# The order of the products in a weight job: high weights first, low weights last

## The diff under test

Each job loops over the input tiles twice: first the two products with the high weight of each tile, then the product with the low weight of each tile. At its start it waits for the rounding of its slot (`hi_done`) and no longer for the split (`lo_done`); the wait for the split stands between the two loops. The waits for input tiles and the statistic stay in the first loop. The gated mixer jobs, which call `product` twice, get the same order within each call.

```diff
             def job(s, hi, lo, ks=range(KT), ready=None, n=S, stat=False):
 
-                pe.wait_ge(lo_done[s], c.next(f"lo{s}"))
+                low = c.next(f"lo{s}")
+                pe.wait_ge(hi_done[s], low - 1)
                 pe.wait_ge(evac[s], c.take(f"evac{s}"))
-                product(s, s, hi, lo, ks, ready, n, stat).then_inc(job_done[s], c.up(f"job{s}"))
-
-            def product(s, bank, hi, lo, ks, ready=None, n=S, stat=False):
+                product(s, s, hi, lo, low, ks, ready, n, stat).then_inc(job_done[s], c.up(f"job{s}"))
+
+            def product(s, bank, hi, lo, low, ks, ready=None, n=S, stat=False):
                 for k in ks:
                     if ready:
                         pe.wait_ge(ready[0], ready[1] + (k + 1))
                     w = slice(k * P, k * P + P)
                     pe.matmul(ps[bank][:, 0:n], w_hi[:, s, w], hi[:, k, 0:n], start=k == ks[0], stop=False)
-                    pe.matmul(ps[bank][:, 0:n], w_lo[:, s, w], hi[:, k, 0:n], start=False, stop=False)
-                    last = pe.matmul(ps[bank][:, 0:n], w_hi[:, s, w], lo[:, k, 0:n], start=False, stop=k == ks[-1])
+                    pe.matmul(ps[bank][:, 0:n], w_hi[:, s, w], lo[:, k, 0:n], start=False, stop=False)
                     if stat == "tiles":
...
                     elif stat and k == 3:
                         statistic(n)
+                pe.wait_ge(lo_done[s], low)
+                for k in ks:
+                    w = slice(k * P, k * P + P)
+                    last = pe.matmul(ps[bank][:, 0:n], w_lo[:, s, w], hi[:, k, 0:n], start=False, stop=k == ks[-1])
                 return last
...
                     for s in range(2):
-                        pe.wait_ge(lo_done[s], c.next(f"lo{s}"))
+                        low = c.next(f"lo{s}")
+                        pe.wait_ge(hi_done[s], low - 1)
                         pe.wait_ge(evac[s], c.take(f"evac{s}"))
                         if s == 0:
                             pe.wait_ge(m_ready, c.now("m") + 5)
-                        product(s, 2 + s, m_hi, m_lo, range(1))
-                        product(s, s, m_hi, m_lo, range(1, 5)).then_inc(job_done[s], c.up(f"job{s}"))
+                        product(s, 2 + s, m_hi, m_lo, low, range(1))
+                        product(s, s, m_hi, m_lo, low, range(1, 5)).then_inc(job_done[s], c.up(f"job{s}"))
```

## The program it belongs to

```python
for l in range(DEPTH):
    x = x + 0.5 * swiglu(rmsnorm(x, g_ffn1[l]), w_ffn1_gate[l], w_ffn1_up[l], w_ffn1_down[l])
    u = rmsnorm(x, g_mix[l])
    p = u @ w_in[l]
    ...
    gates = jax.nn.sigmoid(u @ w_gate[l] + b_gate[l]).reshape(Bsz, S, N_BRANCHES, D)
    merged = gates[:, :, 0] * y_a + gates[:, :, 1] * y_b + gates[:, :, 2] * y_c
    x = x + merged @ w_out[l]
    x = x + 0.5 * swiglu(rmsnorm(x, g_ffn2[l]), w_ffn2_gate[l], w_ffn2_up[l], w_ffn2_down[l])
```

## Baseline

| | us |
|---|---|
| median of 3 runs | 3919.85 |
| lowest and highest run | 3910.45, 3925.37 |
| span of the profiled execution | 3912.7 |
| TensorE busy (share of the span) | 3614.0 (92%) |
| GpSimd busy | 1371.3 (35%) |
| VectorE busy | 1663.7 (43%) |
| ScalarE busy | 1250.4 (32%) |

### Its profile

The page is one execution under the profiler, slowest core; times in us unless marked ns, Lnnn a source line. Parts: engine busy times, 40 slices in busy tenths (PEclk is TensorE's granted clock), DMA queues, the critical chain, the costliest instruction groups (busy, mean ns, idle before and its releaser), DMA issues.

```text
span 3912.7 us, 48749 instructions
## 1 busy us (share of the span) xinstructions
PE 3614.0 (92%) x16759; PEld 2934.3 (75%) x16759; DVE 1663.7 (43%) x2199; ACT 1250.4 (32%) x1772; POOL 1371.3 (35%) x564
## 2 busy tenths in 40 slices
PE   8999998989999999999988999998879877779997
PEld 6887875678888788878756878885668866557886
DVE  4224135546422533242354552335666665334225
ACT  4223123543322422232345332224551012223222
POOL 3445420244444444443112444443110004224443
PEclk9999998999999999999989999998998988889999
DMA  3223310122222322232111322222110002112222
GB/s 112 96 97 118 98 65 25 60 92 96 91 97 97 103 96 97 96 122 84 38 52 60 109 89 97 96 97 86 44 54 1 1 28 92 53 54 86 96 97 91
DMA packets 86866, 309.56 MB, mean 79 GB/s; under 512 B 9775, under 2 KB 11825, under 8 KB 86244
## 3 DMA queue, kind: packets, MB, share of 16 engines
q1 hardware_dynamic: 82512, 297.96, 22.6%
q10 hardware_dynamic: 4244, 10.14, 0.9%
HBM read 305.89 MB, written 2.17 MB: 79 GB/s over the span
## 4 chain that ended last, share of the span: by engine, by line
PE 84%; DVE 7%; issue 4%; ACT 3%; POOL 1%; ACTq 0%; DVEq 0%; DMA 0%; POOLq 0%
PE ps L402 24%; PE ps L404 23%; PE ps L403 23%; PE ps L802 1%; POOL w_lo L380 1%; PE ps L810 1%; PE ps L568 1%; PE ps L806 1%; PE ps L549 1%; DVE T L1378 1%; PE ps L715 1%; PE ps L459 1%; DVE m_lo L1394 1%; PE ps L461 1%; PE ps L869 1%
## 5 line engine op out<-in xcount | busy, mean ns | idle before, releaser
L380 POOL TENSOR_TENSOR w_lo<-raw,w_hi 128x1024 fp32r<-128x1024 f32 x560 | 1371.1, 2448 | 2514.5 <-ACT w_hi L899 2514.5
L402 PE MATMUL ps<-u_hi,w_hi 128*128 128x512 f32 (+1 forms) x2987 | 1180.7, 395 | 50.1 <-DVE pt L1686 22.0
L403 PE MATMUL ps<-u_hi,w_lo 128*128 128x512 f32 (+1 forms) x2987 | 1160.5, 389 | 0.0
L404 PE MATMUL ps<-u_lo,w_hi 128*128 128x512 f32 (+1 forms) x2987 | 1159.9, 388 | 0.0
L899 ACT ACTIVATE w_hi<-raw 128x1024 fp32r<-128x1024 f32 x560 | 592.7, 1059 | 1602.0 <-PE ps L404 1591.5
L402 PEld LDWEIGHTS ps<-u_hi,w_hi 128*128 128x128 f32 x2987 | 571.5, 191 | 180.6 <-issue 31.3
L403 PEld LDWEIGHTS ps<-u_hi,w_lo 128*128 128x128 f32 x2987 | 571.8, 191 | 115.8 <-issue 6.4
L404 PEld LDWEIGHTS ps<-u_lo,w_hi 128*128 128x128 f32 x2987 | 570.6, 191 | 114.7
L402 PE MATMUL ps<-m_hi,w_hi 128*128 128x512 f32 x1344 | 534.3, 398 | 22.1 <-DVE m_lo L1394 15.3
L404 PE MATMUL ps<-m_lo,w_hi 128*128 128x512 f32 x1344 | 528.0, 393 | 0.0
L403 PE MATMUL ps<-m_hi,w_lo 128*128 128x512 f32 x1344 | 528.0, 393 | 0.0
(11 more groups left out here) (388 smaller groups left out, 2785.4 us busy)
## 6 DMA issues: line engine op xcount, KB each, us to landing
raw<-jobs SPq DMA_DIRECT2D x560, 512.0 KB, 3.2
tab<-vec_dram ACTq DMA_DIRECT2D x8, 448.0 KB, 5.0
tab<-dft_in ACTq DMA_DIRECT2D x2, 1156.0 KB, 5.5
x<-x_in SPq DMA_DIRECT2D x4, 512.0 KB, 7.4
out<-x SPq DMA_DIRECT2D x8, 256.0 KB, 2.0
tab<-chunk_in ACTq DMA_DIRECT2D x1, 1024.0 KB, 4.9
tab<-mem_in ACTq DMA_DIRECT2D x1, 1024.0 KB, 4.8
tab<-vec_dram ACTq DMA_DIRECT2D x4, 128.0 KB, 7.7
```

Of the source, the lines that this page charges most:

```text
L380: pool.tensor_tensor(w_lo[:, s], raw[:, s], w_hi[:, s].bitcast(F32), ALU.subtract).then_inc(lo_done[s], 1)
L402: pe.matmul(ps[bank][:, 0:n], w_hi[:, s, w], hi[:, k, 0:n], start=k == ks[0], stop=False)
L403: pe.matmul(ps[bank][:, 0:n], w_lo[:, s, w], hi[:, k, 0:n], start=False, stop=False)
L404: last = pe.matmul(ps[bank][:, 0:n], w_hi[:, s, w], lo[:, k, 0:n], start=False, stop=k == ks[-1])
```

## Expected

TensorE was taken to set the time, with 84% of the chain of waits. Gaining 10 to 12 us and losing 25 us, most reaching the end, gave about 13 us more: 3,932 us, range 3,903 to 3,955.

## Timing with the edit

New time over old: 1.0057, so slower.

The changed kernel took 3942.24 us (median of 4 runs, 3934.11 to 3944.02) beside 3922.39 us for the kernel before (4 runs, 3910.45 to 3925.37). The ratio is 1.0057, with a 95% interval of 1.0043 to 1.0071: slower by 0.57%, or 22 us (17 to 28). The profiled execution has a span of 3941.9 us. In the kernel after, line 403 is the product of the high weight with the high input, line 404 that with the low input, line 415 the product with the low weight, line 420 the statistic and line 904 the rounding on ScalarE.

A forecast was written before the change was run, and what follows sets the result against it.

The forecast's parts named there:

- The likeliest case: Whole kernel: time within 0.5% of before, chance 0.62; faster by over 0.5% had 0.12, slower by over 0.5% had 0.26.
- The gain of the earlier start: At job starts, TensorE's 15 waits for the low weights, 16.8 us in all, would go; 10 to 12 us gained.
- jobs of five tiles: These first do one tile alone, so only two products (0.45 us) cover the split; less gain was expected there.
- The loss: In jobs meeting input tiles as they are made, low-weight products slide behind the last tile or statistic; 25 us lost.
- the count of the jobs with little slack: Jobs that had little slack would begin to wait: an estimated five jobs at 1.6 us, 8 us.
- The nine recorded waits for the low input half: At the nine waits for m_lo, 5 to 7 products slide behind, 1.1 to 1.6 us a job, about 12 us.
- The statistic: After six waits for the statistic, 16 products follow in place of 12, 0.9 us each, about 5 us lost.
- The strongest way to the other side: Split's 1% of the wait chain, about 39 us, all freed and half the added waits hidden: about 3,893 us.

## Review

### Why the prediction was right, and which terms were off

The main cause of the slowdown is the order of the products in the first down job of each feed-forward part. Such a job reads the tiles that the gate and up jobs have just written, and meets the last of them as VectorE makes it. In the old order 15 to 21 products of the earlier tiles cover that making; in the new order only 10 to 14 do, and the products with the low weight come after the last tile. With only the first-slot down jobs (slot 0, 60 of 560 jobs, among them these) put back to the old order, the changed kernel took 3917.88 us beside 3917.27 us before (ratio 0.9998, 0.9988 to 1.0008); with only those jobs changed, the kernel before took 3946.31 us (ratio 1.0059). The change as a whole had cost 0.57%.

- **The direction and the time.** The forecast was 3,932 us with a range of 3,903 to 3,955, on a base of 3919.85 us; 3942.24 us was measured. The likeliest case had been a change within 0.5%, at 0.62, and slower by more had 0.26; the ratio of 1.0057 lies just on the slower side of that bound, and its interval of 1.0043 to 1.0071 spans it. The added time was forecast as 13 us and measured as 22 us (17 to 28). The range was 52 us wide, so that the time fell inside it says little; what held is that both effects had been named, with the loss the larger one.
- **The gain of the earlier start was right.** It had been put at 10 to 12 us of the 16.8 us that TensorE waited for the split. With every job that waits tile by tile put back to the old order, so that only the harmless part of the change is left, the kernel took 3908.51 us, 0.26% or 10 us faster than before. With the new order but the wait for the split at the start of the job, it took 3950.71 us; the step from there to the change (1.0083 to 1.0057) is 10 us again. The rest of the 16.8 us turned into other waits: two jobs then waited 5.8 us for the rounding on ScalarE, and the 256-column jobs waited 2.7 us longer for VectorE, which paces them. These lie in one stretch, where four of the fifteen waits had stood (10.1 us): from the job ahead of them to the end of the 256-column jobs it took 145.6 us before and 142.3 us after, 3.3 us less. The other eleven waits (6.8 us) went altogether. Among them are six of 0.40 us at jobs of five tiles, of which the prediction had doubted that two products would be cover enough; they were.
- **The loss had the right mechanism and was sized too small.** The forecast was 25 us; the order alone measured 33 us (26 to 39). The step that failed is the count of the jobs with little slack: five of them were expected to begin to wait, at 1.6 us. In fact all ten down jobs over eight tiles did, for 1.22 to 1.29 us each. They had shown no wait before, and so were no row in the list of waits, but in the timeline the last tile was ready at 117.46 us for a product due at 117.64 us, a slack of 0.18 us, in the first down job of the first feed-forward. That job took 5.45 us before and 7.02 us after, 1.57 us more; the ten took 6.96 to 7.03 us after.
- **The nine recorded waits for the low input half were priced too high.** They were put at 12 us, which takes all nine to lengthen. Five of them belong to down jobs over six tiles, where 5 products (1.13 us) slide: in the first feed-forward the wait went from 1.07 to 2.17 us. Two belong to the mixers' output, where 7 slide: from 2.64 to 4.22 us. The other two stand at the first gated mixer job of each layer, which waits for its five tiles at once, so that nothing can slide; they stayed at 2.38 us. That is 5 x 1.13 + 2 x 1.58 = 8.8 us. So of the two errors in the loss one took back 3 us of what the other (8 us forecast, 15.7 us by the trace) was short of.
- **The statistic was right.** Behind each of the six waits for the norm's statistic 16 products in place of 12 were to follow, which was put at 5 us; these waits grew by 4.6 us (14.9 to 19.5 us): five of the six by 0.7 to 1.1 us, the sixth not at all.
- **The rows add up to the measurement.** 10 x 1.57 + 8.8 + 4.6 = 29 us lost, less 10 us gained, is 19 us, inside the measured 17 to 28 us. Runs of the two kernels at equal mean clock lie 18 to 22 us apart (the last section has them).
- **The strongest way to the other side did not come about.** It supposed that GpSimd's whole 1% of the chain of waits, 39 us, would come free. That share did go to 0%, but VectorE's rose from 7 to 9% and ScalarE's from 3 to 4%, and the measured gain is 10 us.

The wait for the last tile in the down job over six tiles of the first feed-forward, before and after, shows the slide (start, duration, instruction, idle time before it and what ended it; the first product of a tile is on line 402 before and on line 403 after). The timeline of the kernel before:

```profile
356.91 0.50 PE L402 MATMUL ps<-m_hi,w_hi 128*128 128x512 f32 x1 [1.07 <-DVE m_lo L1394]
```

And that of the kernel after:

```profile
358.81 0.52 PE L403 MATMUL ps<-m_hi,w_hi 128*128 128x512 f32 x1 [2.17 <-DVE m_lo L1399]
```

The difference, 1.10 us, is the 5 low-weight products of the five earlier tiles (5 x 0.227 = 1.13 us) that no longer cover the wait.

### What to carry to other kernels

Where an engine waits for its operands one after another, work that needs only the early ones is what covers the late one; a reordering that hides the wait for one operand (here the weights' low half, 10 us gained) must not move such work behind the wait for another (here the input tile that is made last, and the statistic, about 30 us lost). Choose the order by job: the late-weights order for jobs whose input is complete and the tile order for jobs that meet their input as it is made took 3908.51 us where either order for all took more. Before a reordering is priced, look in the timeline at the slack of the jobs that show no wait, because a list of waits holds none of those that are just in time.

### What the runs showed of the hardware

A wait in the middle of a stream of products costs nothing that can be seen when it is already satisfied. In the kernel after, a job's products with the high weight, the wait for the split and its eight products with the low weight run on without a gap; the timeline (start, duration; lines 403 and 404 are the products with the high weight, line 415 those with the low weight, `x8` is eight in a row):

```profile
1002.04 0.39 PE L403 MATMUL ps<-u_hi,w_hi 128*128 128x512 f32 x1
1002.26 0.39 PE L404 MATMUL ps<-u_lo,w_hi 128*128 128x512 f32 x1
1002.49 1.98 PE L415 MATMUL ps<-u_hi,w_lo 128*128 128x512 f32 x8
1004.30 0.39 PE L403 MATMUL ps<-u_hi,w_hi 128*128 128x512 f32 x1
```

From 1002.49 to 1004.30 us are 8 products of 0.227 us, so neither the wait nor the next job's start left a gap. Nor did two products in a row with the same weights save a load: the profile pages of both kernels count 16759 weight loads.

The scatter between runs of one kernel, up to 0.5%, goes with TensorE's granted clock. The 18 runs of the kernel before reach from 3907.16 us at a mean granted clock of 0.963 to 3926.83 us at 0.957, a step as large as the effect of the change. Compared at equal clock, 0.960, the order of the kernels stands: the change took 3940.77 us (one run), the order alone 3950.08 us (one run), the change with the down jobs put back 3917.76 to 3919.30 us, the kernel before 3918.39 to 3921.64 us, and the change with all jobs that wait by tile put back 3907.83 to 3909.51 us. The kernel before with the down jobs alone changed has no run at 0.960; at 0.959 it took 3946.13 us beside 3922.91 and 3923.18 us of the kernel before. For the change itself the other levels say the same: 3943.72 and 3944.02 us at 0.959, and 3934.11 us at 0.962 beside 3914.12 to 3915.90 us. So the scatter of the clock is noise on this comparison and not its main cause.

It is not wholly apart from the change, though. In the profiled execution of the kernel after, the clock was at its lower level right behind the longer wait in three of the five down jobs over six tiles, where it had stayed at 1.00 in the kernel before; here is the first feed-forward, before and after (window; length, busy us of PE, PEld, DVE, ACT and POOL, granted clock, DMA share, GB/s):

```profile
357.00:360.60 3.60, 3.60 (x16) 2.98 (x17) 2.06 (x3) 2.19 (x3) 1.54 (x1) 1.00 0.50 150
359.30:362.50 3.20, 3.20 (x9) 2.47 (x8) 0.03 (x1) 0.16 (x1) 0.00 (x0) 0.50 0.50 164
```

These three jobs took 7.33 to 7.90 us, the two others 6.48 and 6.53 us, and the five 5.36 to 5.43 us before. The two profiled executions lie 29 us apart, at mean clocks of 0.962 and 0.959. How often the clock falls there in other executions is not shown: in the kernel with the new order alone it was at 1.00 in the same job.

The mean granted clock is a mix of two levels. Two stretches of the kernel before, in the same form:

```profile
3210.00:3213.00 3.00, 3.00 (x8) 2.32 (x8) 3.00 (x7) 0.00 (x0) 0.00 (x0) 0.50 0.50 175
1000.00:1012.00 12.00, 12.00 (x55) 9.94 (x54) 4.10 (x5) 3.28 (x4) 5.07 (x2) 1.00 0.31 94
```

At a granted clock of 1.00 (2.4 GHz), in a stretch of unbroken jobs, products start every 0.227 us. At 0.50 (1.2 GHz) they start every 0.43 us. Ahead of that stretch TensorE had products to run without a break up to 3205 us, 0.23 us apart at the last, and then stood idle for 1.42 us and 1.91 us with two short products of 256 columns between, as the timeline of the kernel before shows:

```profile
3204.97 0.39 PE L403 MATMUL ps<-m_hi,w_lo 128*128 128x512 f32 x1
3205.20 0.39 PE L404 MATMUL ps<-m_lo,w_hi 128*128 128x512 f32 x1
3207.01 0.70 PE L416 MATMUL ps<-T,ones 128*128 128x256 f32 x2 [1.42 <-DVE T L1671]
3209.62 0.80 PE L402 MATMUL ps<-m_hi,w_hi 128*128 128x512 f32 x1 [1.91 <-POOL w_lo L380]
3210.21 0.63 PE L403 MATMUL ps<-m_hi,w_lo 128*128 128x512 f32 x1
3210.64 0.63 PE L404 MATMUL ps<-m_lo,w_hi 128*128 128x512 f32 x1
```

The Trainium skill, in "TensorE: Matmul & The Clock Gate", section "Back-to-back issue gap", gives N / 1.2 ns at the lower clock and N / 2.4 + 2.5 ns at the upper one as the gap of isolated products, 426.7 and 215.8 ns for 512 columns, and about 131 ns for a sustained stream of weight loads and products of 512 columns. The trace agrees at the lower clock (0.43 us). At the upper one these float32 products, each with a weight load of its own, started every 0.227 us, 11 ns above the formula and 96 ns above the figure for a stream, and the measurement decides.
